# Stick-breaking attention scores: two passes instead of three, with the keys' high part kept in both partition halves

## The diff under test

Q_hi and Q_lo become one tensor Q_two. For head r its own 64 partitions hold the head's high part and the other 64 hold the same head's low part. K_hi holds the head's high keys in both halves (a ScalarE copy, `key_twice`); K_lo keeps zeros in the other half. One pass of K_hi against Q_two thus gives hi x hi and hi x lo together, and a second pass of K_lo gives lo x hi. The meta rows take two passes for each head, four for a pair where there were three. ScalarE and VectorE handle queries head by head (64 partitions at a time), the meta keys take six small copies where there were two. In the start section the order is head by head, the first meta keys are made behind a weight split, and the first `meta_scores` stands behind the first `value_strip`.

```diff
-    KM_hi = sb("KM_hi", [P, MROWS], F32R, quad_small)
+    KM_hi = sb("KM_hi", [P, 2, MROWS], F32R, quad_small)
...
-    Q_hi = sb("Q_hi", [P, 2, SEQ], F32R, quad)
-    Q_lo = sb("Q_lo", [P, 2, SEQ], F32R, quad)
+    Q_two = sb("Q_two", [P, 2, 2, SEQ], F32R, quad)
...
@@ GpSimd
-            for n, x in enumerate((K_hi, K_lo)):
-                if r or n:
-                    pool.wait_ge(keys_padded, 2 * r + n)
-                nc.gpsimd.memset(as_f32(x[other, :, r, :]), 0.0).then_inc(keys_padded, 1)
+            if r:
+                pool.wait_ge(keys_padded, r)
+            nc.gpsimd.memset(as_f32(K_lo[other, :, r, :]), 0.0).then_inc(keys_padded, 1)
+        for n, x in enumerate((KM_hi, KM_lo)):
+            pool.wait_ge(keys_padded, 2 + n)
+            nc.gpsimd.memset(as_f32(x[:, :, :]), 0.0).then_inc(keys_padded, 1)
@@ TensorE
-        def scores(t, r, at, s, g):
-
-            pe.wait_ge(strip_free, at.strip(s) + 1)
+        def scores(t, r, at, s, g, p):
+
+            if r:
+                pe.wait_ge(strip_free, at.strip(s) + 1)
+            else:
+                pe.wait_ge(q_low, p + 1)
+            pe.wait_ge(k_twice, 2 * p + r + 1)
...
-                mm3(dst, split(K_hi, K_lo, ALL, t, r, slice(META + b * P, META + (b + 1) * P)),
-                    split(Q_hi, Q_lo, ALL, t, slice(b * P, SEQ)), b < 3, False)
+                for n, keys in enumerate((K_hi, K_lo)):
+                    nc.tensor.matmul(dst, keys[:, t, r, META + b * P:META + (b + 1) * P], Q_two[:, t, r, b * P:SEQ],
+                                     start=b < 3 and n == 0, stop=False, skip_group_check=True)
@@ meta_scores
-            mm3(psum[0:MROWS, 7, :], (KM_hi[:, :], KM_lo[:, :]), split(Q_hi, Q_lo, ALL, t, ALL), True, False,
-                mk_pe.step("m_scores"))
+            for r in range(2):
+                for n, keys in enumerate((KM_hi, KM_lo)):
+                    m = nc.tensor.matmul(psum[0:MROWS, 7, :], keys[:, r, :], Q_two[:, t, r, :],
+                                         start=r == 0 and n == 0, stop=False, skip_group_check=True)
+            m.then_inc(*mk_pe.step("m_scores"))
@@ quad_body and start
             value_strip(at, 0, 0, 0, slice(0, MROWS))
+            if not has_d:
+                meta_scores(0, 0)
             logs(g)
...
-        pe.wait_ge(keys_padded, 4)
-        scores(0, 0, at, 1, 0)
-        meta_scores(0, 0)
+        pe.wait_ge(keys_padded, 2)
+        scores(0, 0, at, 1, 0, 0)
         pe.wait_ge(quad_ready, 4)
         pe.wait_ge(keys_padded, 8)
@@ ScalarE
+        def key_twice(t, r, p):
+            own, other = halves(r)
+            act.wait_ge(k_high, 2 * p + r + 1)
+            a(K_hi[other, t, r, :], as_f32(K_hi[own, t, r, :]), ACT.Copy).then_inc(k_twice, 1)
+
+        def query_hi(t, at, s, r):
+            own, other = halves(r)
             strips(at, s)
-            a(Q_hi[:, t, :], psum[:, at.bank(s), :], ACT.Copy, scale=SB_DH ** -0.5).then_inc(*qk_act.step("Q_hi"))
+            a(Q_two[own, t, r, :], psum[own, at.bank(s), :], ACT.Copy, scale=SB_DH ** -0.5).then_inc(q_high, 1)
...
             weights(g + 1)
-            query_hi(1, at, 3)
+            for r in range(2):
+                query_hi(1, at, 3, r)
+                key_twice(1, r, p + 1)
             meta_weights(p)
...
-        key_hi(0, at, 0, 0)
-        query_hi(0, at, 1)
+        for r in range(2):
+            key_hi(0, at, 0, r)
+            query_hi(0, at, 1, r)
+            key_twice(0, r, 0)
         act.wait_ge(ones_ready, 1)
@@ VectorE
         def meta_keys_of(t, at, s):
             dve.wait_ge(strip_free, at.strip(s) + 1)
-            twice = [P, 2, 2, META]
-            v.tensor_copy(KM_hi[:, :].rearrange("p (h r m) -> p h r m", h=2, r=2),
-                          as_f32(K_hi[:, t, :, 0:META]).unsqueeze(1).broadcast_to(twice))
-            v.tensor_copy(KM_lo[:, :].rearrange("p (h r m) -> p h r m", h=2, r=2),
-                          as_f32(K_lo[:, t, :, 0:META]).unsqueeze(1).broadcast_to(twice)).then_inc(km_ready, 1)
+            for r in range(2):
+                own, other = halves(r)
+                for dst, rows, x in ((KM_hi, own, K_hi), (KM_hi, other, K_hi), (KM_lo, own, K_lo)):
+                    ins = v.tensor_copy(dst[rows, r, :].rearrange("p (h r m) -> p h r m", h=2, r=2)[:, :, r, :],
+                                        as_f32(x[own, t, r, 0:META]).unsqueeze(1).broadcast_to([SB_DH, 2, META]))
+            ins.then_inc(km_ready, 1)
+
+        def query_low(t, at, s, r, p):
+            own, other = halves(r)
+            dve.wait_ge(q_high, 2 * p + r + 1)
+            stt(Q_two[other, t, r, :], psum[own, at.bank(s), :], SB_DH ** -0.5,
+                as_f32(Q_two[own, t, r, :]), ALU.mult, ALU.subtract).then_inc(strip_free if r else q_low, 1)
...
-        key_lo(0, at, 0, 0)
-        query_lo(0, at, 1, 0)
+        for r in range(2):
+            key_low(0, at, 0, r, 0)
+            query_low(0, at, 1, r, 0)
+        first_lo_of(1)
         dve.wait_ge(keys_padded, 4)
         meta_keys_of(0, at, 0)
-        first_lo_of(1)
         split_lo(at, 0)
```

More of the change, by code:

```diff
@@ L272, in build @@
     quad_small = ExitStack()
-    KM_hi = sb("KM_hi", [P, MROWS], F32R, quad_small)
-    KM_lo = sb("KM_lo", [P, MROWS], F32R, quad_small)
+    KM_hi = sb("KM_hi", [P, 2, MROWS], F32R, quad_small)
+    KM_lo = sb("KM_lo", [P, 2, MROWS], F32R, quad_small)
     VM = sb("VM", [P, 2, P], F32, quad_small)
@@ L428, in build @@
     km_ready = sem("km_ready")
-    qk_act = Steps(sem("qk_act"), ["K_hi0", "K_hi1", "Q_hi"])
+    k_high = sem("k_high")
+    k_twice = sem("k_twice")
+    q_high = sem("q_high")
+    q_low = sem("q_low")
     mk_act = Steps(sem("mk_act"), ["m_abs", "m_exp", "m_ln", "m_hi", "am_exp", "am_hi"])
@@ L971, in quad_body @@
             meta_logs(0, p, g)
-            scores(0, 1, at, 1, g + 1)
+            scores(0, 1, at, 1, g + 1, p)
             pe.wait_ge(v_dve.sem, v_dve.at("VM_lo", i))
@@ L980, in quad_body @@
             outputs(0, 1, g + 1, p)
-            scores(1, 0, at, 3, g + 2)
+            scores(1, 0, at, 3, g + 2, p + 1)
             meta_outputs(0, p)
@@ L994, in quad_body @@
             meta_logs(0, p + 1, g + 2)
-            scores(1, 1, at, 3, g + 3)
+            scores(1, 1, at, 3, g + 3, p + 1)
             outputs(1, 0, g + 2, p + 1)
@@ L1005, in quad_body @@
             if has_next:
-                scores(0, 0, at, ns + 1, g + 4)
+                scores(0, 0, at, ns + 1, g + 4, p + 2)
             meta_outputs(1, p + 1)
@@ L1446, in meta_weights, with halves, key_hi @@
             a(m_hi[0:MROWS, :], m_f[0:MROWS, :], ACT.Copy).then_inc(*mk_act.step("am_hi"))
-        def key_hi(t, at, s, p):
+        def halves(r):
+            return (slice(SB_DH * x, SB_DH * (x + 1)) for x in (r, 1 - r))
+        def key_hi(t, at, s, r):
+            own, other = halves(r)
             strips(at, s)
[L1450 to L1455, removed]
+            a(wide(K_hi[own, t, r, :]), strip_view(at.bank(s), FULL)[own], ACT.Copy).then_inc(k_high, 1)
+        def key_twice(t, r, p):
[4 more added lines that the diff above has]
+            own, other = halves(r)
             strips(at, s)
-            a(Q_hi[:, t, :], psum[:, at.bank(s), :], ACT.Copy, scale=SB_DH ** -0.5).then_inc(*qk_act.step("Q_hi"))
+            a(Q_two[own, t, r, :], psum[own, at.bank(s), :], ACT.Copy, scale=SB_DH ** -0.5).then_inc(q_high, 1)
         def value_hi(at, half):
@@ L1484, in quad_body @@
             softplus(g + 1)
-            key_hi(1, at, 2, p + 1)
+            for r in range(2):
+                key_hi(1, at, 2, r)
             weights(g + 1)
-            query_hi(1, at, 3)
+            for r in range(2):
+                query_hi(1, at, 3, r)
+                key_twice(1, r, p + 1)
             meta_weights(p)
@@ L1497, in quad_body @@
             if has_next:
-                key_hi(0, at, ns, p + 2)
+                for r in range(2):
+                    key_hi(0, at, ns, r)
             weights(g + 3)
             if has_next:
-                query_hi(0, at, ns + 1)
+                for r in range(2):
+                    query_hi(0, at, ns + 1, r)
+                    key_twice(0, r, p + 2)
             meta_weights(p + 1)
@@ L2185, in y_lo, with halves, key_low @@
             v.tensor_tensor(Y_lo[:, t, :], Y[:, :], as_f32(Y_hi[:, t, :]), ALU.subtract).then_inc(y_lo_ready, 1)
+        def halves(r):
+            return (slice(SB_DH * x, SB_DH * (x + 1)) for x in (r, 1 - r))
+        def key_low(t, at, s, r, p):
+            own, other = halves(r)
+            dve.wait_ge(k_high, 2 * p + r + 1)
+            ins = v.tensor_tensor(wide(K_lo[own, t, r, :]), strip_view(at.bank(s), FULL)[own],
+                                  wide(as_f32(K_hi[own, t, r, :])), ALU.subtract)
+            if r:
+                ins.then_inc(strip_free, 1)
         def key_lo(t, at, s, p):
             for r in range(2):
[L2189 to L2195, removed]
+                key_low(t, at, s, r, p)
```

(18 more changed lines are left out.)

## What the kernel has to compute

```python
def stick_breaking(q, k, v):
    ...
        z = jnp.einsum('bhtd,bhsd->bhts', q_blk, k_pre) * scale
        ...
        valid = (s_pos[None, :] < t_pos[:, None]) & (s_pos[None, :] >= PAD)
        log_not = jnp.where(valid, jax.nn.log_sigmoid(-z), 0.0)
        after = lax.cumsum(log_not, axis=3, reverse=True) - log_not
        a = jnp.where(valid, jnp.exp(jax.nn.log_sigmoid(z) + after), 0.0)
        outs.append(jnp.einsum('bhts,bhse->bhte', a, v_pre))
```

## Where the time went without the edit

| quantity | before |
|---|---|
| median of 3 runs | 1830.77 us (1830.52 to 1831.32) |
| the profiled execution, its own time | 1831.15 us |
| span of its trace | 1829.3 us |
| mean granted TensorE clock | 0.997 |
| TensorE busy (PE) | 1799.5 us, 98% |
| VectorE busy (DVE) | 1281.3 us, 70% |
| ScalarE busy (ACT) | 812.4 us, 44% |
| window 27 to 40 us: PE, DVE, ACT busy | 12.16, 9.67, 10.06 us of 13 |
| window 60 to 130 us: PE, DVE, ACT busy | 70.00, 45.29, 48.91 us of 70 |

### One profiled run, no edit

One profiled execution on the slowest core, in us unless ns is written; L12 is line 12 of the kernel. 1 busy time (PEld: TensorE's weight loads), 2 busy tenths in 40 slices (PEclk: granted clock), 3 DMA queues, 4 the chain that ended last, 5 costly groups with the idle time before them and its releaser, 6 DMA issues.

```text
span 1829.3 us, 27260 instructions
## 1 busy us (share of the span) xinstructions
PE 1799.5 (98%) x10778; PEld 1594.2 (87%) x10778; DVE 1281.3 (70%) x1741; ACT 812.4 (44%) x1027; POOL 179.3 (10%) x97
## 2 busy tenths in 40 slices
PE   9999999999999999999999999999999999999996
PEld 8898989887888878788888999998898888999995
DVE  7566665753654737446587878887898786888786
ACT  5666666533223323224453343344545752343342
POOL 2000000010000000000001234230000001224310
PEclk9999999999999999999999999999999999999998
DMA  5012111132222221222512322322476412232331
GB/s 187 26 67 70 46 46 47 47 127 81 70 86 86 83 89 46 92 70 92 183 51 92 116 92 92 115 93 95 113 185 179 144 70 93 97 111 92 103 105 46
DMA packets 25986, 170.25 MB, mean 93 GB/s; under 512 B 2736, under 2 KB 5040, under 8 KB 6320
## 3 DMA queue, kind: packets, MB, share of 16 engines
q1 hardware_dynamic: 24176, 156.51, 24.5%
q0 software_dynamic: 1728, 12.58, 3.3%
HBM read 154.40 MB, written 2.10 MB: 86 GB/s over the span
## 4 chain that ended last, share of the span: by engine, by line
PE 90%; DVE 5%; ACT 2%; issue 2%; DMA 0%; POOL 0%; DVEq 0%; SPq 0%; ACTq 0%
PE psum L705 28%; PE psum L707 28%; PE psum L706 28%; DVE normed L1992 1%; PE psum L907 1%; PE psum L902 1%; PE psum L1049 1%; DVE h L2082 1%; ACT w_hi L1334 1%; PE psum L856 0%; ACT X_hi L1334 0%; PE psum L928 0%; PE psum L1255 0%; DMA h<-in_xfm 0%; ACT std L1334 0%
## 5 line engine op out<-in xcount | busy, mean ns | idle before, releaser
L705 PE MATMUL psum<-X_hi,w_hi 128*128 128x512 f32 (+2 forms) x1392 | 463.7, 333 | 2.8 <-issue 1.2
L707 PE MATMUL psum<-X_hi,w_lo 128*128 128x512 f32 (+2 forms) x1392 | 457.3, 329 | 0.0
L706 PE MATMUL psum<-X_lo,w_hi 128*128 128x512 f32 (+2 forms) x1392 | 457.2, 328 | 0.0
L1975 DVE TENSOR_TENSOR w_lo<-w_raw,w_hi 128x2048 fp32r<-128x2048 f32 x121 | 278.5, 2303 | 93.8 <-ACT w_hi L1334 93.4
L1334 ACT ACTIVATE w_hi<-w_raw 128x2048 fp32r<-128x2048 f32 x133 | 253.6, 1907 | 186.7 <-PE psum L707 149.6
L705 PEld LDWEIGHTS psum<-X_hi,w_hi 128*128 128x128 f32 x1392 | 262.6, 189 | 30.6 <-issue 5.9
L706 PEld LDWEIGHTS psum<-X_lo,w_hi 128*128 128x128 f32 x1392 | 263.0, 189 | 25.9 <-issue 2.4
L707 PEld LDWEIGHTS psum<-X_hi,w_lo 128*128 128x128 f32 x1392 | 262.5, 189 | 23.5
L705 PE MATMUL psum<-M_hi,w_hi 128*128 128x512 f32 x320 | 124.6, 389 | 0.0
L706 PE MATMUL psum<-M_lo,w_hi 128*128 128x512 f32 x320 | 124.6, 389 | 0.0
L707 PE MATMUL psum<-M_hi,w_lo 128*128 128x512 f32 x320 | 124.5, 389 | 0.0
(11 more groups left out here) (364 smaller groups left out, 3989.8 us busy)
## 6 DMA issues: line engine op xcount, KB each, us to landing
w_raw<-in_units SPq DMA_DIRECT2D x140, 1024.0 KB, 4.9
w_lo<-w_raw POOLq DMA_DIRECT2D x12, 1024.0 KB, 6.9
h<-in_xfm SPq DMA_DIRECT2D x4, 528.0 KB, 5.6
h<-in_xfm SPq DMA_DIRECT2D x1, 2112.0 KB, 9.3
decay<-in_dec SPq DMA_DIRECT2D x4, 512.0 KB, 5.6
out<-h SPq DMA_DIRECT2D x4, 264.0 KB, 2.3
out<-h SPq DMA_DIRECT2D x2, 496.0 KB, 2.9
rot<-in_consts SPq DMA_DIRECT2D x1, 528.0 KB, 6.9
```

The source lines that it names most:

```text
L705: nc.tensor.matmul(dst, w2[0], x2[0], start=first, stop=False, skip_group_check=True)
L706: nc.tensor.matmul(dst, w2[0], x2[1], start=False, stop=False, skip_group_check=True)
L707: m = nc.tensor.matmul(dst, w2[1], x2[0], start=False, stop=last, skip_group_check=True)
L1975: v.tensor_tensor(lo, w_raw[at.ring(j)][:, :], as_f32(hi), ALU.subtract).then_inc(w_lo_ready, 1)
```

## Timing with the edit

Run time stayed within half a per cent, up by 0.14%.

The kernel with the change takes 1833.94 us (median of 22 runs, 1831.30 to 1835.33), the kernel before 1830.89 us (22 runs, 1830.39 to 1831.89): 3.05 us slower, ratio 1.0014 with a 95% interval of 1.0008 to 1.0020. The spread of the runs has grown too, from 1.5 to 4.0 us.

A forecast was written before the change was run, and what follows sets the result against it. The prediction took TensorE to bound the kernel from 60 to 130 us, where the change acts. It summed 9.3 - 1.6 - 0.6 - 0.4 = 6.7 us faster, to 1824.1 us (range 1821.8 to 1827.2).

The forecast's parts named there:

- The passes removed: Each head's scores: one pass of 512, 384, 256 and 128 columns fewer, gaining 0.62 us, 9.3 us for fifteen heads.
- The fourth meta pass: Meta rows of seven pairs: one added pass of 0.23 us each, a cost of 1.6 us together.
- The new waits: In the attention: meta weights come 1.8 us later, just inside the scores' time; 0.4 us allowed for new waits.
- The start: Start section: TensorE idles some 2 us between scores and values, four meta passes add 0.9 us; loss about 0.6 us.
- The other side: Eight pairs: longer ScalarE and VectorE queues make TensorE wait 1.3 us each, 10 us, ending at 1834.5 us; chance 0.05.

## Review

### Why the prediction was wrong

The forecast was 1824.1 us, 6.7 us faster; the change made the kernel 3.05 us slower. The mechanism by which it was meant to gain, a pass less for each key block of every head, is there in full. What failed is the price of the waits that the new operations bring (0.4 us forecast, 7.1 measured) and that of the start section with its idle TensorE (0.6 us forecast, 2.6 measured).

The main cause is ScalarE's order of work. For seven of the eight pairs of heads, ScalarE's operations on the meta weights (the attention weights over the 16 meta rows) stand behind four operations (two query halves, two copies of the keys) where one stood, and begin 2.58 us after the projection of the queries instead of 0.49. TensorE reaches the matmuls that use them, the meta outputs, and waits 0.66 us; as the matmuls behind such a wait also start further apart, 0.93 us are lost each time, 6.5 us in all. Moving only one of the four ScalarE operations, a copy of 0.64 us, behind the meta weights cut the 0.93 us to 0.26 and turned 3.05 us slower than the kernel before into 1.91 us faster, 1829.60 against 1831.51 us. VectorE's added operations stayed as they were in that run, so they are not what TensorE waited for.

Point by point:

- The passes removed: forecast 0.62 us for a head, measured 0.63 (a head's scores from first block to last mask 1.45 us instead of 2.08). Right; fifteen heads give 9.5 us.
- The fourth meta pass: forecast 0.23 us for a pair, and the passes of the trace stand 0.23 us apart. Right, 1.6 us.
- The new waits: the meta weights were to come 1.8 us later, "just inside the scores' time", and 0.4 us was allowed for all new waits. This is the step that failed. In the kernel before, the meta weights of one pair were ready at 112.54 us (VectorE's last operation on them, m_lo, starts at 111.86 and takes 0.68) and needed at 114.50: a slack of 1.96 us. The new ScalarE operations use up 2.09 us of it, and the removed passes themselves take another 0.63 us, for they were what covered the wait. 2.72 - 1.96 leaves 0.76 us short in each pair, close to the 0.82 us by which the gap ahead of the meta outputs grew. The rows for this sum were in the trace of the kernel before. The 1.8 us were three operations at 0.60 us, a little too few; but even 1.8 + 0.63 - 1.96 leaves 0.47 us short. The delay fits into the 2.08 us that a head's scores took before, and not into the 1.45 us they take once the passes are gone: the forecast counted the removed passes as gain and left them standing as cover. Four heads' scores, those behind the low part of the values (V_lo), also came later by 0.6 us in all.
- The start: forecast a loss of 0.6 us, measured 2.60 (from the warming matmuls ahead of the first scores to the first matmul of the logs, behind the values, it takes 16.20 us instead of 13.60). The idle time was foreseen (2 us; it was 2.35), so was, nearly, the start of the values (near 35.0 us; 35.34) and the four meta passes (0.9 us; 0.94). The values wait there for a weight split on VectorE (w_lo) that stands behind both heads' subtractions, as the forecast said. What the forecast left out is that the granted clock falls after such an idle time: 0.56 and 0.58 from 36 to 40 us, triples 0.64 us apart instead of 0.36, 1.54 us. With nine warming matmuls in the gap and nothing else changed the clock stayed at 1.00, the first logs came 1.49 us sooner and the kernel took 1832.71 us, 1.20 us above the kernel before. With the weight split moved ahead of the second head's subtractions, so that the gap shrank to 1.07 us, the clock stayed at 1.00 too, the first logs came 2.77 us sooner and the kernel took 1831.97 us, 0.46 us above the kernel before.
- The sum of the terms as measured: start 2.6, fourth passes 1.6, waits 6.5, V_lo 0.6, passes removed -9.5, together +1.8 us. In the trace the last head's outputs start 1.53 us later than before, 1.7 us if one counts from the warming matmuls ahead of the first scores, which stood 0.15 us earlier.
- Behind the attention, where the change touches nothing, the trace loses another 1.5 us, 1.3 of it in one place: ScalarE waits 1.21 us for a weight load near 1450 us, and its next operation starts 2.52 us behind the one ahead of it instead of 1.21. So of the 3.05 us the attention accounts for about 1.7. The kernel with the copy and the weight split both moved ran with and without that wait, at 1827.80 and 1826.00 us, so it is no fixed cost of one program; the two traces of the kernel before don't have it. That the change causes it is not shown.
- The other side: the forecast named longer ScalarE and VectorE queues, 1.3 us in each pair, as the strongest way to a slower kernel. That is what came, at 0.93 us in seven pairs and from ScalarE alone, but it was given 1 chance in 20. The condition could have been worked out from the slack above. That its 1834.5 us lies so near the 1833.94 measured is luck: its waits were to cost 10 us, where they cost 6.5, and the start and the wait near 1450 us made up the rest.

With both causes mended, the copy moved behind the meta weights and the weight split ahead of the second head's subtractions, the kernel took 1827.33 us, 4.18 us faster than the kernel before: 7.2 of the 9.75 us by which the forecast was off. The start is the smaller of the two. What is left is mostly the 0.26 us in each of seven pairs, the fall behind V_lo and the wait near 1450 us.

### What to carry to other kernels

When matmuls are taken out, they may have been the cover of some other engine's chain: put the slack of each chain that ends there (ready against needed, from the timeline) beside both the work added to the chain and the matmuls removed. When operations are added to an engine that is only half busy, the question is not its share but what stands behind them in its order; put what TensorE needs next first, and copies that are needed later last. An idle stretch of TensorE is to be priced with the slow matmuls that may follow it.

### What the runs showed of the hardware

- In the trace of the change TensorE stood idle for 2.35 us between the scores and the values, ran at the full granted clock for the next 0.8 us and then at less: 0.56 and 0.58 in the windows from 36 to 40 us, 1.00 again from 40 us on while the matmuls went on. In the trace with one copy moved, where the idle time is the same, the fall came within 0.3 us of the values' start, and the granted clock was 0.50 from 36 to 38 us, which is the 1.2 GHz level, half of 2.4. Gaps of 1.07 us at the same place and of 0.66 us in the body left the clock at 1.00. The Trainium skill, on the page TensorE: Matmul & The Clock Gate, section "Part 1: The HAM clock gate", names 1.2 and 2.4 GHz as the two states of this clock and says that "the default state is throttled, and activity releases the throttle"; the triples, 0.64 us apart in the slow stretch and 0.36 behind it, agree.
- The runs spread over 4.0 us with the change, over 1.2 us with the warming matmuls added and over 1.5 us in the kernel before. A part of this goes with the clock: the change's five runs with a mean granted clock of 0.997 took 1831.30 to 1832.67 us, its seventeen with 0.996 took 1832.44 to 1835.33; with one copy moved the three at 0.997 took 1827.97 to 1828.51 us and the seven at 0.996 took 1829.42 to 1830.54. It is not the whole, for with the weight split moved all ten had 0.997 and still spread over 2.4 us. The Trainium skill says in the same section of TensorE: Matmul & The Clock Gate that the number of slow matmuls at the start of one and the same kernel varies from run to run; that the slow stretch here varies in the same way is likely, but only one trace of the change was taken.
- An operation of ScalarE over 64 partitions took as long as one over 128: 0.59 us for 64x512 against 0.60 us for 128x512 in the kernel before. Splitting the queries by heads thus doubled their ScalarE time.
- One weight load of 1 MB landed so late in some runs that ScalarE waited 1.2 to 1.4 us for it, and in time in others of the same kernel, with another load of the same size in flight beside it.
